# Sixteen places in turn for the mixed tiles of v, in place of three

## What was changed

The mixed tiles go to sixteen places of 2 KB a partition instead of three. Tiles 0 to 31 use eight places in the memory of two sums of x (XR[1][5] and XR[1][6]), which VectorE writes in groups 11 and 12; tiles 32 to 51 use the three old places; tiles 52 to 63 use the old three, three places in the second buffer of weight sums (plain blocks of x until then) and two in a plain block of x. Each place has its semaphore; a tile waits for the store of the tile that had its place before. The two sums of x, the weight sums of the second slab and the first use of SZ wait for all stores of the places they cover.

```diff
--- before.py
+++ after.py
@@ -79,6 +79,14 @@
 def mx_tiles(h, tp): return [4 * (4 * (h // 2) + 2 * tp + t) + 2 * (h % 2) + dh for t in range(2) for dh in range(2)]
 
 
+
+MX_SLOT = [8 + n % 8 for n in range(32)] + [(n - 32) % 3 for n in range(32, 52)]
+MX_SLOT += [3, 4, 5, 2, 0, 1, 6, 7, 2, 0, 1, 6]
+
+MX_TURN = [MX_SLOT[:n].count(MX_SLOT[n]) for n in range(64)]
+MX_ALL = [MX_SLOT.count(i) for i in range(16)]
+
+
 LOAD_AT = {w: LAST_Q[w - 3] + 1 if w - 3 >= NV else 0 for w in range(NV + 2, NSLAB)}
 SUMS_AT = {w: LAST_Q[w - 2] + 1 if w - 2 >= NV else 0 for w in range(NV + 1, NSLAB)}
 
@@ -162,6 +170,9 @@
     CC = view(T_O + 20480, 8192, F32, "p (k t) -> p k t", k=16)
     WSB = view(T_O + 28672, 2048, BF16, "p (h t) -> p h t", h=8)
     MX = [view(T_O + 30720 + i * 2048, 2048, F32) for i in range(3)]
+    MX += [view(R2_O + 10240 + i * 2048, 2048, F32) for i in range(3)]
+    MX += [view(R2_O + 28672 + i * 2048, 2048, F32) for i in range(2)]
+    MX += [view(XB + 5 * 8192 + i * 2048, 2048, F32) for i in range(8)]
 
     MXB = view(T_O, 8192, F32, "p (s t) -> p s t", s=4)
     UB = view(T_O + 12288, 8192, F32, "p (s t) -> p s t", s=4)
@@ -234,7 +245,7 @@
     s_rs = nc.alloc_semaphore("s_rs")
     s_mp = nc.alloc_semaphore("s_mp")
     s_mx = nc.alloc_semaphore("s_mx")
-    s_mxs = [nc.alloc_semaphore("s_mxs%d" % i) for i in range(3)]
+    s_mxs = [nc.alloc_semaphore("s_mxs%d" % i) for i in range(16)]
     s_xs = nc.alloc_semaphore("s_xs")
     s_ws = nc.alloc_semaphore("s_ws")
     s_q = nc.alloc_semaphore("s_q")
@@ -473,7 +484,7 @@
                         e.wait_ge(s_y, 4 * n + k - 1)
                     else:
                         for i in range(3):
-                            e.wait_ge(s_mxs[i], 16 * len(range(i, 64, 3)))
+                            e.wait_ge(s_mxs[i], 16 * MX_ALL[i])
                     e.activation(out=SZ[k % 2], in_=bank(q, k), func=AF.Silu).then_inc(s_con, 1)
         for j in range(8):
             for tp in range(2):
@@ -546,6 +557,9 @@
                         5: ((0, 0), (0, 1), ALU.add), 6: ((1, 0), (1, 1), ALU.add)}[b]
             for t in range(4):
                 e.wait_ge(s_x[tp * 4 + t], 32)
+            if tp == 1 and b >= 5:
+                for m in range(8 + 4 * (b - 5), 12 + 4 * (b - 5)):
+                    e.wait_ge(s_mxs[m], 16 * MX_ALL[m])
             e.tensor_tensor(out=XRF[tp][b], in0=xplain(tp, *i), in1=xplain(tp, *j), op=op).then_inc(s_xs, 1)
 
 
@@ -559,6 +573,8 @@
                 e.wait_ge(s_v, 8 * 14)
             elif w == NV + 1:
                 e.wait_ge(s_v, 128)
+                for m in range(3, 6):
+                    e.wait_ge(s_mxs[m], 16 * MX_ALL[m])
             elif w == W_OWN:
                 e.wait_ge(s_ys, 16 * 32)
             else:
@@ -611,9 +627,9 @@
                 n = 4 * g + i
                 dc = 2 * v_head(g, i // 2) + i % 2
                 e.wait_ge(s_mp, n + 1)
-                if n >= 3:
-                    e.wait_ge(s_mxs[n % 3], 16 * (n // 3))
-                e.scalar_tensor_tensor(out=MX[n % 3].rearrange("p (c t) -> p c t", c=4),
+                if MX_TURN[n] > 0:
+                    e.wait_ge(s_mxs[MX_SLOT[n]], 16 * MX_TURN[n])
+                e.scalar_tensor_tensor(out=MX[MX_SLOT[n]].rearrange("p (c t) -> p c t", c=4),
                                        in0=ps[:, 4 + i, :].rearrange("p (c t) -> p c t", c=4), scalar=pp_lnvg(dc),
                                        in1=CC[:, dc, :].unsqueeze(1).broadcast_to([128, 4, 128]),
                                        op0=ALU.mult, op1=ALU.add).then_inc(s_mx, 1)
@@ -1039,12 +1055,12 @@
             for i in range(4):
                 n = 4 * g + i
                 e.wait_ge(s_mx, n + 1)
-                e.dma_start(out=mx_d[y_uz(v_head(g, i // 2), tp)][:, 2 * (i % 2) + t, :], in_=MX[n % 3]).then_inc(s_mxs[n % 3], 16)
+                e.dma_start(out=mx_d[y_uz(v_head(g, i // 2), tp)][:, 2 * (i % 2) + t, :], in_=MX[MX_SLOT[n]]).then_inc(s_mxs[MX_SLOT[n]], 16)
 
         def load_mx(n):
             h, tp = divmod(n, 2)
             for i in mx_tiles(h, tp):
-                e.wait_ge(s_mxs[i % 3], 16 * (i // 3 + 1))
+                e.wait_ge(s_mxs[MX_SLOT[i]], 16 * (MX_TURN[i] + 1))
             if n > 0:
                 e.wait_ge(s_um, 4 * n)
             else:
```

## What the kernel has to compute

```python
v = jax.nn.gelu(v).reshape(bsz, nc, CHUNK, A_HEADS, A_HEAD_DIM)
v = layer_norm(v, ln_g.reshape(A_HEADS, A_HEAD_DIM), ln_b.reshape(A_HEADS, A_HEAD_DIM))
w = jnp.where(causal[None], w_s, jnp.zeros_like(w_s))
mixed = jnp.einsum('hts,bcshd->bcthd', w, v)
mixed = mixed + jnp.transpose(b_s)[None, None, :, :, None]
return (u * mixed).reshape(bsz, s, A_WIDTH)
```

## Where the time went without the edit

| | |
|---|---|
| median of 3 executions | 2481.96 us (2479.34 to 2679.41) |
| the profiled execution: its own time, its span | 2479.79 us, 2478.2 us |
| spans of the eight cores | 2468.4 to 2478.2 us |
| TensorE matmuls busy | 2420.7 us, 98% of the span |
| VectorE, ScalarE, GpSimd busy | 1672.3, 500.0, 341.6 us |
| share of the chain of waits: TensorE, transfers | 91%, 6% |
| of these, transfers from SBUF to mx_s | 2% |
| stores to mx_s | 64 of 256 KB, median 4.3 us from issue to landing |
| L616, VectorE | 64 tiles, median 750 ns, idle for 41.2 us in 12 waits for stores to mx_s |
| 0 to 35 us | TensorE busy 9.32 us |
| 62 to 110 us | TensorE busy 44.40 of 48 us, share of transfers 0.94 |
| 110 to 275 us | TensorE busy 164.72 of 165 us, share of transfers 0.48 |
| 275 to 293 us | TensorE busy 13.78 of 18 us, share of transfers 0.90 |

### One profiled run, no edit

The page is one execution under the profiler, slowest core; times in us unless marked ns, Lnnn a source line. Parts: engine busy times, 40 slices in busy tenths (PEclk is TensorE's granted clock), DMA queues, the critical chain, the costliest instruction groups (busy, mean ns, idle before and its releaser), DMA issues.

```text
span 2478.2 us, 38450 instructions; the slowest of 8 cores (2468.4 to 2478.2 us)
## 1 busy us (share of the span) xinstructions
PE 2420.7 (98%) x12804; PEld 1208.6 (49%) x12804; DVE 1672.3 (67%) x2720; ACT 500.0 (20%) x777; POOL 341.6 (14%) x313
## 2 busy tenths in 40 slices
PE   5999999999999999999999999999998999999998
PEld 4899644444444444444444444444443444444443
DVE  2688766666676876867768764444457888884866
ACT  1122233333312122121121222222220000000211
POOL 2111121212100000000000000000002223221432
PEclk9999999999999999999999999999999999999999
DMA  9744645444546465656452234455489589659562
GB/s 160 144 107 104 136 107 136 127 113 117 118 69 120 90 114 96 102 94 116 85 107 53 58 87 143 125 148 136 121 276 281 172 272 301 224 184 320 194 228 96
DMA packets 89038, 358.03 MB, mean 144 GB/s; under 512 B 7440, under 2 KB 40336, under 8 KB 59536
## 3 DMA queue, kind: packets, MB, share of 16 engines
q0 software_dynamic: 19920, 151.01, 32.2%
q1 hardware_dynamic: 59936, 195.64, 23.9%
q10 hardware_dynamic: 8992, 8.92, 1.0%
HBM read 363.94 MB, written 125.83 MB: 198 GB/s over the span
## 4 chain that ended last, share of the span: by engine, by line
PE 91%; DMA 6%; DVE 1%; issue 1%; POOL 0%; DVEq 0%; SPq 0%; ACT 0%; ACTq 0%; POOLq 0%
PE ps L295 74%; PE ps L422 9%; PE ps L312 7%; DMA mx_s<-arena 2%; DMA arena<-y_s 1%; DMA arena<-xT 1%; DMA arena<-wo_s 1%; PE ps L333 1%; PE ps L326 0%; DVE arena L566 0%; DVE arena L681 0%; DVE arena L642 0%; DVE arena L616 0%; DVE ps L607 0%; POOL arena L1020 0%
## 5 line engine op out<-in xcount | busy, mean ns | idle before, releaser
L295 PE MATMUL ps<-arena 128*128 128x512 bf16 x8960 | 1942.8, 380 | 17.8 <-DVE arena L642 10.0
L295 PEld LDWEIGHTS ps<-arena 128*128 128x128 bf16 x8960 | 875.9, 98 | 1076.3 <-issue 28.7
L566 DVE TENSOR_TENSOR arena<-arena 128x1024 bf16<-128x1024 bf16 x480 | 333.8, 739 | 16.5 <-DMA arena<-wo_s 16.3
L312 PE MATMUL ps<-arena 128*128 128x256 bf16 x2048 | 231.7, 276 | 25.8 <-DMA arena<-xT 24.8
L312 PEld LDWEIGHTS ps<-arena 128*128 128x128 bf16 x2048 | 202.2, 99 | 52.2 <-issue 26.8
L422 PE MATMUL ps<-arena 128*128 128x512 bf16 x1024 | 221.2, 379 | 0.0
L432 ACT ACTIVATE arena<-ps 128x512 f32<-128x512 f32 x160 | 95.5, 597 | 598.8 <-PE ps L295 586.2
L578 DVE TENSOR_TENSOR arena<-ps,arena 128x512 f32<-128x512 f32 x160 | 109.8, 686 | 126.1 <-PE ps L295 126.0
L946 POOL DMA_DIRECT2D arena<-w_q x64 | 34.8, 544 | 1146.8 <-PE ps L295 1099.7
L583 DVE TENSOR_TENSOR arena<-arena,ps 128x512 f32<-128x512 f32 x160 | 110.0, 687 | 98.4 <-PE ps L295 87.3
L588 DVE TENSOR_TENSOR ps<-arena,ps 128x512 f32<-128x512 f32 x160 | 111.3, 696 | 84.7 <-PE ps L295 78.0
(11 more groups left out here) (63 smaller groups left out, 1015.2 us busy)
## 6 DMA issues: line engine op xcount, KB each, us to landing
arena<-w_q POOLq DMA_DIRECT2D x64, 1024.0 KB, 11.3
g_s<-arena SPq DMA_DIRECT2D x32, 1024.0 KB, 6.6
arena<-g_s SPq DMA_DIRECT2D x64, 512.0 KB, 11.0
arena<-wo_s POOLq DMA_DIRECT2D x32, 1024.0 KB, 10.3
y_s<-arena SPq DMA_DIRECT2D x32, 768.0 KB, 6.1
arena<-y_s SPq DMA_DIRECT2D x24, 1024.0 KB, 15.6
mx_s<-arena SPq DMA_DIRECT2D x64, 256.0 KB, 4.3
arena<-mx_s SPq DMA_DIRECT2D x16, 1024.0 KB, 7.4
```

The lines of the kernel that those rows point to most:

```text
L295: m = e.matmul(out, lhs[:, k], rhs[:, k], start=(k == 0 and not more), stop=(k == 7), skip_group_check=more)
L312: m = e.matmul(ps[:, n % 4, 0:256], xk[:, c // 2, k // 2, (c % 2) * 128:(c % 2 + 1) * 128], wv[:, k, :], start=(k == 0), stop=(k == KC - 1))
L566: e.tensor_tensor(out=SUMF[sums_of(w)][:, k], in0=plainf(w, ai, aj), in1=plainf(w, bi, bj), op=op).then_inc(s_ws, 1)
```

## Timing with the edit

The kernel needs nearly the same time, 0.26% less.

The changed kernel takes 2473.24 us (median of 10 executions, 2472.51 to 2478.07). The ratio to the kernel before is 0.9974, 95% interval 0.9964 to 0.9984; of about 2480 us that is 6 us less (4 to 9 us by the interval).

The account below looks back on a forecast made before the run. The prediction took TensorE, busy for 98% of the span, to bound the kernel. It summed 3.7 + 3.0 - 1.5, about 5 us saved, to 2477 us, between 2469 and 2486 us, with a 0.97 chance of within 2%.

Parts of the forecast that it names:

- Only what reaches TensorE counts: Whole kernel: VectorE loses 41.2 us waiting for stores, but only the 7.9 us that reach TensorE count.
- The first groups give 3.7 us, between 110 and 275 us there is nothing: First groups: waits of 0.25 + 3.17 + 0.28 us go nearly whole; from 110 to 275 us TensorE is busy 164.72 of 165 us.
- A later slab takes 1.5 us back: Slab issued at 84.0 us: earlier stores meet full transfer engines, hardly 1 us of room, so 1.5 us is taken off.
- The stronger form: Same slab: prompt stores double its time, TensorE waits about 13 us at half of a group, time ends near 2487 us.
- At quad 1, 3 of 4.22 us go: Before quad 1: 3 of 4.22 us saved; the tile before the last still needs a place stored shortly before, about 277 us.

## Looking back

### Why the prediction was right

The main cause of the gain: VectorE no longer stands still with a scaled tile until an old tile's store has landed, and so no longer comes late to TensorE at two places. In the mean of the eight cores TensorE waited 3.97 us for VectorE in the first groups and lost 3.32 us around quad 1; after the change it is 0 and 1.33 us. With stores held back but all sixteen places kept, the last mix ahead of quad 0 starts at 268.45 us instead of 274.12, so in the first groups it is the freed VectorE and not the earlier stores that brings the time.

**Only what reaches TensorE counts.** Right. The prediction set VectorE's 41.2 us of waits aside and counted TensorE's idle time of 7.9 us. VectorE's waits fell by 32 us in the mean of the cores (39.5 to 7.1), and the kernel gained about 6. With extra places for only the last twelve tiles VectorE still stood 34 us for stores, and yet the whole gain at quad 1 was there (1.33 us lost on every core).

**The first groups give 3.7 us, between 110 and 275 us there is nothing.** Right in mechanism: these waits are 0 on all eight cores, and beyond 112 us only two cores had any before (0.6 us each, near 170 us). The size lacked what comes behind a wait, 1.9 us in the mean of the cores net of what the new wait for the slab brings: a lower granted clock (0.76 in the mean of 110 to 115 us, behind 3.17 us of idle time; at most 1.4 of the 1.9 us by an estimate from the clock) and mixes that run in pieces. The prediction priced the wait and not what came behind it.

**A later slab takes 1.5 us back.** Right in the mean, by a larger delay on half of the chip: no core waited for that slab of weights before, and after the change the four cores of one die wait 1.6 to 2.9 us for it and those of the other not at all, 1.22 us in the mean of all. The run with stores held back until it had landed shows the cause: from issue to landing it takes 8.7 to 12.0 us there, against 12.3 to 17.0 us in the changed kernel, and the wait is gone on every core. Why the second die was spared, with slabs no slower than before the change (12.3 to 13.5 against 12.7 to 14.5 us), is not shown; with extra places for the first 32 tiles alone, two of its cores waited too (2.3 and 2.0 us). The stronger form, a doubled slab time of about 28 us and a slower kernel, didn't come; the longest slab of any run took 19.2 us and cost 5.1 us of waiting, on one core of the kernel with only the early places.

**At quad 1, 3 of 4.22 us go, since the last tiles still need places stored shortly before.** Right in size for the slowest core (2.9 us, to 1.33 us), wrong in the reason. The prediction left 1.2 us to stores of tiles that had left their places shortly before. The remaining 1.33 us is the same on all eight cores, and no store is behind it: VectorE has quad 0's combinations ahead of the scaled tile in its fixed order, and four of the cores waited the same 1.33 us at this place before the change. A store of the kind that the prediction had in mind holds VectorE for 1.68 us at the third tile on the slowest core, under products that run anyway, and on five cores none does. So the size of this term is luck. Also the 4.22 us was one core's; the mean of the cores was 3.32 us, and so the gain there 2.0 us and not 3.

**The sum.** Forecast: 5 us, 2477 us. Measured: a ratio of 0.9974 (0.9964 to 0.9984), about 6 us, 2473.24 us. The term left out is what comes behind the waits (1.9 us more gain in the first groups, and about 0.4 us of clock around quad 1, where two cores had 0.93 from 286 to 310 us before and all have 1.00 after); the one too large is quad 1 (by 1 us). They pull in opposite directions, and about 1.5 us of what was won up to quad 1 isn't found in the mean span at the end, which no run here explains. That 5 us came so close to 6 is therefore in part luck; the two places where time was won, and the slab that took some back, are not.

### What to carry to other kernels

A pool of buffers that is too small is worth only what its owner's lateness costs the engine that sets the time: read that engine's idle rows, over all cores, and look behind each idle stretch too, since here a lower clock and work broken into pieces added 1.9 us to 2.75 us of waits. More buffers let stores start sooner, and those then share the transfer engines with loads that have a deadline; with the buffers there, one can hold the stores back until the critical load has landed, which here made the early part 1.6 us shorter still. A wait read on one core is a sample: at quad 1 the slowest core's was 4.22 us and the mean 3.32. And once a wait is gone, what stays in its place may be the engine's own order of work, which no further buffer mends.

### What the runs showed of the hardware

Some short idle stretches of TensorE cost more than themselves: the 128 products after one of 3.17 us took 14.61 us instead of 14.14, the 64 products after one of 2.93 us took 8.70 instead of 7.15, and on core 1 of the kernel before the 128 products behind three stretches of 1.95, 0.67 and 0.17 us in a row took 15.61 instead of 14.14. An idle stretch of 1.57 us cost nothing further (7.15 us), nor did one of 2.57 us on another core, while one of 2.68 us on a third did (8.65 us).

Stores on one engine's queue slow a load on another's: with the 256 KB stores of the mixed tiles let go as the tiles come, the slabs of w_v issued between 82 and 94 us took 12.0 to 17.2 us to land, with all stores from the fifth on held back until the first of these slabs had landed 8.7 to 12.5. The Trainium skill (DMA: Bandwidth & Descriptors, Queues, rings and completion order) states that each transfer engine takes turns between the queues that have work. This agrees with the slab's landing times; how the turns are shared out no run here shows.
